# The up weights of the second gate-and-up block: issued by GpSimd instead of SP

### Which function is being tuned?

```python
h = rms_norm(x, norm_mix)
q, k, v, u, z = jnp.split(h @ w_in, ...)
y = jnp.concatenate([rms_norm(moba_attention(q, k, v, rel_bias), out_norm_b),
                     rms_norm(chunked_gmlp(u, z, ...), out_norm_a)], axis=-1)
x = x + y @ w_out
h = rms_norm(x, norm_ffn)
x = x + (jax.nn.silu(h @ w_gate) * (h @ w_up)) @ w_down
return rms_norm(x, norm_final)
```

### Which lines change?

The up loads of block 1 (`u2` with `n[0] == 1`, eight loads of 512 KB) are left out of SP's loop. GpSimd issues them in a loop of its own, placed behind `rs_2` and ahead of `rs_3`, over its own queue. Each has a semaphore of its own, `pool_landed[r]`; the counts of the others leave them out. Places and waits for free places stay as they were; `source`, `wait_free` and the load itself move out of SP's program into functions that take the engine.

```diff
+        def by_pool(r):
+            kind, n = LOADS[r] if LOADS[r][0] == "x" else UNITS[LOADS[r][1]]
+            return kind == "u2" and n[0] == 1
+
+        pool_landed = {r: sem(f"pool_landed{r}") for r in range(len(LOADS)) if by_pool(r)}
+
         def wait_landed(eng, what):
             r = LOAD_OF[what]
-            eng.wait_ge(landed[SLOT[r]], 16 * USE[r])
+            if by_pool(r):
+                eng.wait_ge(pool_landed[r], 16)
+            else:
+                eng.wait_ge(landed[SLOT[r]], 16 * sum(SLOT[n] == SLOT[r] and not by_pool(n) for n in range(r + 1)))
...
+        def load(eng, r):
+            src = source(LOADS[r])
+            if len(src.shape) == 3:
+                place = place_of(SLOT[r]).rearrange("p (k n) -> p k n", k=2)
+            else:
+                place = place_of(SLOT[r])[:, 0:src.shape[1]]
+            return eng.dma_start(place, src)
+
         @block.sync
         def _(sp):
             for r, what in enumerate(LOADS):
-                wait_free(r)
+                if by_pool(r):
+                    continue
+                wait_free(sp, r)
...
                 elif r > 1:
-                    sp.dma_start(place, src).then_inc(landed[SLOT[r]], 16)
+                    load(sp, r).then_inc(landed[SLOT[r]], 16)
...
             pool.tensor_tensor(rs_2, ms_2, half[:, 0:1], ALU.pow).then_inc(rs_2_ready, 1)
+            for r in range(len(LOADS)):
+                if by_pool(r):
+                    wait_free(pool, r)
+                    load(pool, r).then_inc(pool_landed[r], 16)
             pool.wait_ge(ms_3_ready, 1)
             pool.tensor_tensor(rs_3, ms_3, half[:, 0:1], ALU.pow).then_inc(rs_3_ready, 1)
```

More of the change, by code:

```diff
@@ L319, in chunks_of, with source @@
             return [(c, min(4, block_tiles(b) - 4 * c)) for c in range(2)]
+        def source(what):
+            kind, n = what if what[0] == "x" else UNITS[what[1]]
+            if kind == "x":
+                return t["xT"][2 * P * n:2 * P * (n + 1), :].rearrange("(k p) n -> p k n", p=P)
+            if kind == "q":
+                return t["w_in"][2 * P * n:2 * P * (n + 1), 0:HALF].rearrange("(k p) n -> p k n", p=P)
+            if kind in ("kv", "uz"):
+                c = HALF if kind == "kv" else 3 * HALF
+                return t["w_in"][P * n:P * (n + 1), c:c + D]
+            if kind in ("a", "b"):
+                r = P * n + (HALF if kind == "a" else 0)
+                return t["w_out"][r:r + P, :]
+            if kind == "d":
+                return t["w_down"][P * n:P * (n + 1), :]
+            b, k = n
+            w = t["w_gate" if kind == "g" else "w_up"]
+            return w[P * k:P * (k + 1), D * b:D * b + P * block_tiles(b)]
@@ new lines, in wait_free @@
+        def wait_free(eng, r):
+            slot = SLOT[r]
+            name, n = PLACES[slot]
+            if TAKEN.get(slot) == r and name != "raw":
+                if name == "kT":
+                    eng.wait_ge(scores_done, PAIRS)
+                elif name == "late":
+                    wait_used(eng, "kv", KT - 1)
+                elif name == "hz":
+                    wait_used(eng, "uz", KT - 1)
+                else:
+                    eng.wait_ge(pv_done, PAIRS)
+            elif BEFORE[r] is not None:
+                kind, i = LOADS[BEFORE[r]]
+                if kind == "x":
+                    eng.wait_ge(sq_ready, i + 1)
+                    eng.wait_ge(h_lo_ready, 2 * i + 2)
+                    eng.wait_ge(hz_ready, i + 1)
+                elif UNITS[i][0] == "kv":
+                    eng.wait_ge(w_lo_ready, UNITS[i][1] + 1)
+                else:
+                    eng.wait_ge(w_used, i + 1)
@@ L365, in _ @@
-            for r, what in enumerate(LOADS):
-                wait_free(r)
[L367 to L371, removed]
+            for r, what in enumerate(LOADS):
+                if by_pool(r):
+                    continue
+                wait_free(sp, r)
                 if r == 0:
+                    src, place = source(what), place_of(SLOT[0]).rearrange("p (k n) -> p k n", k=2)
```

### What does the profiler show before the change?

The page is one execution under the profiler, slowest core; times in us unless marked ns, Lnnn a source line. Parts: engine busy times, 40 slices in busy tenths (PEclk is TensorE's granted clock), DMA queues, the critical chain, the costliest instruction groups (busy, mean ns, idle before and its releaser), DMA issues.

```text
span 178.2 us, 1895 instructions; the slowest of 8 cores (176.9 to 178.2 us)
## 1 busy us (share of the span) xinstructions
PE 155.3 (87%) x707; PEld 80.3 (45%) x707; DVE 46.5 (26%) x98; ACT 40.7 (23%) x63; POOL 29.2 (16%) x34
## 2 busy tenths in 40 slices
PE   0799999999999999987997999999999966777660
PEld 0378888888885334436642332343333522211110
DVE  3463345643234334756324000010000100010010
ACT  2243234222025164494301000230020102010011
POOL 3040764994205000001011100000000000000001
PEclk9999999999999999999999999999999999999996
DMA  6899999999999999999999999999999999999502
GB/s 138 203 321 326 301 289 299 326 331 320 279 345 305 312 285 363 321 313 324 329 320 320 310 335 308 343 360 323 309 329 316 308 301 352 335 331 335 212 11 59
DMA packets 17985, 52.79 MB, mean 296 GB/s; under 512 B 2689, under 2 KB 3510, under 8 KB 17976
## 3 DMA queue, kind: packets, MB, share of 16 engines
q1 hardware_dynamic: 16876, 52.13, 91.3%
q10 hardware_dynamic: 1100, 0.54, 1.4%
HBM read 52.39 MB, written 0.27 MB: 295 GB/s over the span
## 4 chain that ended last, share of the span: by engine, by line
PE 50%; issue 41%; DVE 3%; DMA 2%; POOL 1%; ACT 1%; POOLq 0%; SPq 0%; DVEq 0%
PE ps L805 8%; PE ps L806 8%; PE ps L807 8%; PE ps L888 4%; PE ps L963 4%; PE ps L872 4%; PE ps L894 2%; DMA prob<-in_w_in 2%; PE ps L1007 2%; PE ps L826 1%; PE ps L832 1%; PE ps L941 1%; PE ps L835 1%; PE ps L879 1%; PE ps L932 1%
## 5 line engine op out<-in xcount | busy, mean ns | idle before, releaser
L1009 PE MATMUL ps<-raw,near 128*64 128x512 f32 (+1 forms) x60 | 25.2, 562 | 0.0
L1007 PE MATMUL ps<-raw,near 128*64 128x512 f32 (+1 forms) x60 | 25.0, 560 | 0.2 <-DVE near L773 0.2
L1007 PEld LDWEIGHTS ps<-raw,near 128*64 128x64 f32 x60 | 7.8, 137 | 14.9 <-issue 14.5
L805 PE MATMUL ps<-w_hi,h 128*128 128x512 f32 x32 | 13.0, 408 | 0.0
L806 PE MATMUL ps<-w_lo,h 128*128 128x512 f32 x32 | 12.9, 404 | 0.0
L807 PE MATMUL ps<-w_hi,h 128*128 128x512 f32 x32 | 12.8, 401 | 0.0
L464 POOL TENSOR_TENSOR small<-small 128x1 f32<-128x1 f32 x1 | 0.5, 549 | 71.8 <-DVE small L794 71.8
L963 PE MATMUL ps<-raw,rs_keys 128*64 128x512 f32 x16 | 8.4, 614 | 4.0 <-DMA raw<-in_w_down 4.0
L1007 PE MATMUL ps<-late,near 128*64 128x512 f32 (+1 forms) x24 | 9.7, 542 | 2.3 <-DMA late<-in_w_up 1.5
L574 ACT ACTIVATE sq<-ps,small 128x512 f32<-128x512 f32 (+1 forms) x6 | 3.6, 649 | 34.8 <-PE ps L1009 34.8
L963 PE MATMUL ps<-raw,u_act 128*64 128x512 f32 x20 | 9.4, 600 | 1.9 <-DMA raw<-in_w_down 1.7
(11 more groups left out here) (196 smaller groups left out, 269.6 us busy)
## 6 DMA issues: line engine op xcount, KB each, us to landing
raw<-in_w_down SPq DMA_DIRECT2D x18, 512.0 KB, 19.0
raw<-in_w_in SPq DMA_DIRECT2D x16, 512.0 KB, 18.3
raw<-in_w_gate SPq DMA_DIRECT2D x10, 512.0 KB, 19.3
raw<-in_w_up SPq DMA_DIRECT2D x10, 512.0 KB, 19.0
raw<-in_w_out SPq DMA_DIRECT2D x8, 512.0 KB, 14.4
raw<-in_w_gate SPq DMA_DIRECT2D x5, 384.0 KB, 18.2
raw<-in_w_up SPq DMA_DIRECT2D x5, 384.0 KB, 16.4
late<-in_w_gate SPq DMA_DIRECT2D x3, 512.0 KB, 19.7
```

Source lines behind the costliest of these rows:

```text
L805: pe.matmul(dst, st[0], mv[0], start=start, stop=False)
L1007: g_last = pe.matmul(ps[low, bank, 0:n * P], h2[:, k, :], g[:, cols], start=k == 0, stop=k == KT - 1)
L1009: u_last = pe.matmul(ps[high, bank, 0:n * P], h2[:, k, :], u[:, cols], start=k == 0, stop=k == KT - 1)
```

### How fast was the old version?

| | before |
|---|---|
| time, median of 3 runs | 178.39 us (177.98 to 178.65) |
| the profiled execution's own time | 180.03 us |
| its span, slowest core / all cores | 178.2 us / 176.9 to 178.2 us |
| PE busy | 155.3 us (87%) |
| POOL busy | 29.2 us (16%) |
| HBM read | 52.39 MB, 295 GB/s over the span |
| SP's queue (q1), share of 16 DMA engines | 91.3% |
| granted clock, median of each die | 0.963 and 0.992 |

### Faster or slower?

Change in run time: +0.5%.

| | before | after |
|---|---|---|
| time, median of 16 runs each | 178.45 us (177.71 to 181.62) | 179.53 us (178.93 to 195.66) |
| ratio, 95% interval | | 1.005, 1.003 to 1.0071 |
| longest span of a core, median over runs | 176.8 us (32 runs) | 177.3 us |
| mean of the eight cores' spans | 175.6 us | 176.2 us |
| time minus longest span, median | 1.83 us | 2.19 us |

(The rows of spans of before are from the runs of the unchanged kernel taken beside the experiments.) The kernel is half a per cent slower.

A forecast was written before the change was run, and what follows sets the result against it. The stream of weights through full DMA engines was taken to set the end. Nothing removed, 0 to 1 us of stall added and absorbed by 8.0 us of later waits, plus perhaps some tenths: 178.7 us, range 177.3 to 182.0.

The forecast's parts named there:

- within half a per cent of before: Whole kernel: time stays within half a per cent of the unchanged kernel; chance 0.48.
- a slower one: Whole kernel: time ends slower than within half a per cent of before; chance 0.35.
- The bound: Whole kernel: the stream of weights sets the end, as DMA engines are full at 336 GB/s and TensorE waits.
- The reserve: From 143 us on, nearly all in the down projection: TensorE's 8.0 us of weight waits absorb an earlier stall.
- The share of the engines: While both queues load: GpSimd's queue gets half of the engines' time, so each 512 KB load takes 3.12 us.
- The rival: GpSimd's queue gets a third: 4.7 us a load, eighth 12.7 us late, 183.1 us; no own chance, slower 0.35.
- when the eight land: Block 1's up loads: first lands at 105.2 us, eighth at 127.0, needed at 126.94; perhaps a microsecond of stall.
- Some tenths if loads from GpSimd move data less well: The eight moved loads: some tenths of a us added if descriptors from GpSimd move data less well.
- Faster needs more than 336 GB/s: Full DMA engines: a gain needs two queues to move over 336 GB/s between them; little room seen, chance 0.17.

### Why was the prediction right, and where it was off?

The prediction named 178.7 us, in a range of 177.3 to 182.0, with a time within half a per cent of before as the likeliest outcome and a slower one next. Measured were 179.53 us, a ratio of 1.005 with an interval of 1.003 to 1.0071, so on the border of the two.

**The main cause of the outcome.** Nearly nothing changes because the eight loads only change places in one full stream. The DMA engines work at a share of about 1.00 before and after, at 336 and at 322 to 333 GB/s. TensorE is held up by 5.8 us in the second block of gate and up (means of the cores), and reaches the end some 5.3 us sooner behind it, where it would have waited for weights anyway: 43.9 us instead of 48.8 to 49.6 us. The small loss has two parts. The firm one, 0.36 us or 0.2%, lies outside the cores' spans: the time exceeds the longest span by 2.19 us instead of 1.83. It stayed (2.21 us) when the eight loads were issued 19 us earlier and the stall was gone, it was absent (1.79 us) when ScalarE issued them at the same moment, and absent (1.82 us) when GpSimd issued only four of them. So it comes with GpSimd issuing all eight; by what mechanism is open. The other part, about 0.5 us, lies in the spans, and its cause is not settled: it appeared in both kernels with the eight loads behind `rs_2` and a stall, and was 0.1 to 0.2 us in those that move loads to GpSimd without a stall, but a kernel with only a 4 KB load more on ScalarE showed as much.

**The bound.** That the stream of weights sets the end held. When GpSimd issued the eight loads another 10 us later, the block was held up by 14.8 us and the spans grew by only 4.7 us; only then was no wait for weights left behind the block, and TensorE set the end.

**The reserve.** The prediction took 8.0 us from TensorE's later waits in one core's trace. The kernel that issued the eight loads another 10 us later gave back about 10 us (14.8 - 4.7). The method was sound and the size low. Added-up waits are a floor of the reserve, because each hides some 0.2 us behind the matmul ahead of it, and this floor was already more than was needed. Two things about these 8.0 us were off without harm: they were not nearly all in the down projection, as 2.2 us were for up weights of block 2, and they came from a long execution (178.2 us).

**The share of the engines.** The prediction reckoned with half of the engines' time for the new queue, 3.12 us a load. From the landing of the first to that of the last, at 110.0 and 131.05 us, it was 3.0 us a load, and SP's own loads slowed in step, from 18.2 to 30.6 us to landing. The rival, a third of the time and 183.1 us, did not come. The Trainium skill, in "DMA: Bandwidth & Descriptors", section "Queues, rings and completion order", says that each DMA engine takes turns between the queues it has work for; the 3.0 us a load from the second on agree with two queues in turn.

**The step that missed: when the eight land.** The prediction let the first load land one load's time, 3.1 us, after its issue, and the eighth "just in time", with a stall of 0 to 1 us. The first took 9.0 us on the slowest core (8.2 to 10.7 us over all cores of the kernels in which GpSimd or ScalarE issued such loads), so the whole row of landings is 5 to 6 us late: the eighth landed 30.1 us after the first issue instead of 25, and the block stalled by 5.8 us on the mean of the cores. The missing term is a start of some 6 us for a queue that begins while another holds a full backlog. It is hardly a matter of the bytes: a load of 4 KB alone, issued by GpSimd at the same moment, took 6.0 to 7.0 us to land. That the total came out near is owed to the reserve. What these 6 us consist of was not tried. The Trainium skill, in "DMA: Bandwidth & Descriptors", section "Queues, rings and completion order", says that a semaphore's increment lands only behind all earlier writes of that DMA engine, across its queues; this would hold back the sign of landing, but no run here isolates it.

**Some tenths if loads from GpSimd move data less well.** The loss of some tenths is there, but not for this reason: the engines moved about as much per second, and the 0.36 us lie outside the spans. The term was in the sum by luck of size, not by mechanism.

**Faster needs more than 336 GB/s.** It was argued that two queues would not move more than one. They did not: 322 to 333 GB/s in the windows with both. The Trainium skill, in "DMA: Bandwidth & Descriptors", section "Issuing engines are not separate DMA queues", says that issuing from several engines saves issue time alone; the rates in these windows agree.

### What carries over to other kernels?

Where the DMA engines are full, moving loads to another engine's queue changes only the order in which bytes come; ask for each moved load when it lands against when it is used, and give a queue that starts beside a full one a late first landing (9 us here) and half the rate after it. A stall ahead of a stage that waits for the same stream is given back, here up to about 10 us where the listed waits came to 8.0, so a large hold-up in a trace can be worth next to nothing. And compare the time less the longest span as well as the spans: part of a loss can lie where no row of a trace shows it, and one profiled execution may be off its kernel's usual span (here 178.2 against 176.8 us).

### What did the runs show of the hardware that was not expected?

- Eight loads of 512 KB from GpSimd (1152 packets) lengthen the time by 0.36 us outside all cores' spans, four (576 packets) or one of 4 KB do not. Why is open.
- A queue that starts beside a backlog of SP's loads lands its first 512 KB after 8.2 to 10.7 us, whether its loads come from GpSimd or from ScalarE, though each later one takes only 3.0 us. A single load of 4 KB in the same place takes 6.0 to 7.0 us from GpSimd and 7.1 to 8.5 us from ScalarE.
- With the eight loads issued another 10 us later, TensorE waited 9.05 us in one place, and its granted clock stood at 0.50 (1.2 GHz) from 116 to 124 us; over 112 to 128 us it was 0.68. With the eight loads on ScalarE, one core waited 2.17 us, and its matmuls then took 1.03 to 1.09 us instead of 0.59 to 0.64 us for about 3.4 us. In the profiled execution of the changed kernel, with waits of up to 1.81 us on its slowest core, the clock stayed at 1.00 (2.4 GHz) in the second block. In another profiled execution of it one core waited 2.3 us and kept 1.00, another waited 2.6 us and was at 0.50 over 128 to 130 us.
